# The first projection on the raw input, with the token factor applied where the results are read

**Profile.** The page is one execution under the profiler, slowest core; times in us unless marked ns, Lnnn a source line. Parts: engine busy times, 40 slices in busy tenths (PEclk is TensorE's granted clock), DMA queues, the critical chain, the costliest instruction groups (busy, mean ns, idle before and its releaser), DMA issues.

```text
span 1708.3 us, 21445 instructions
## 1 busy us (share of the span) xinstructions
PE 1687.0 (99%) x8588; PEld 1401.2 (82%) x8588; DVE 1065.2 (62%) x1779; ACT 723.3 (42%) x1155; POOL 154.8 (9%) x144
## 2 busy tenths in 40 slices
PE   8999999999999999999999999999999999999997
PEld 8877777888888888888888888889888888888886
DVE  7355557766665347745769665657554769667565
ACT  5436664322222237476423222535566533332533
POOL 2100000000000000111100000011211100000012
PEclk9999999999999999999999999999999999999998
DMA  4331012555554321221222222221322122222221
GB/s 178 116 112 50 26 50 87 201 196 194 197 197 160 111 99 75 99 84 65 75 99 92 97 90 94 96 99 50 124 99 75 49 99 99 97 91 90 93 99 50
DMA packets 31138, 177.49 MB, mean 104 GB/s; under 512 B 3677, under 2 KB 5869, under 8 KB 13886
## 3 DMA queue, kind: packets, MB, share of 16 engines
q1 hardware_dynamic: 22048, 144.71, 23.6%
q0 software_dynamic: 8608, 31.21, 5.3%
q10 hardware_dynamic: 382, 0.19, 0.0%
HBM read 171.28 MB, written 4.78 MB: 103 GB/s over the span
## 4 chain that ended last, share of the span: by engine, by line
PE 96%; DVE 2%; DMA 1%; ACT 1%; issue 0%; ACTq 0%; DVEq 0%
PE ps L640 29%; PE ps L642 29%; PE ps L641 28%; PE ps L1264 1%; PE ps L1252 1%; PE ps L875 1%; PE ps L905 1%; PE ps L838 1%; DVE h L1905 1%; PE ps L1099 1%; PE ps L897 1%; PE ps L678 1%; PE ps L870 0%; PE ps L836 0%; DMA w_raw<-in_w 0%; PE ps L849 0%
## 5 line engine op out<-in xcount | busy, mean ns | idle before, releaser
L640 PE MATMUL ps<-Xh,w_hi 128*128 128x512 f32 (+2 forms) x1760 | 667.0, 379 | 4.7 <-DVE y L1905 2.1
L642 PE MATMUL ps<-Xh,w_lo 128*128 128x512 f32 (+2 forms) x1760 | 655.7, 373 | 0.0
L641 PE MATMUL ps<-Xl,w_hi 128*128 128x512 f32 (+2 forms) x1760 | 655.6, 373 | 0.0
L1905 DVE TENSOR_TENSOR w_lo<-w_raw,w_hi 128x2048 fp32r<-128x2048 f32 (+1 forms) x161 | 312.2, 1940 | 252.1 <-ACT w_hi L1344 251.8
L640 PEld LDWEIGHTS ps<-Xh,w_hi 128*128 128x128 f32 x1760 | 331.8, 189 | 68.9 <-issue 10.8
L1344 ACT ACTIVATE w_hi<-w_raw 128x2048 fp32r<-128x2048 f32 (+1 forms) x158 | 260.5, 1652 | 294.1 <-DMA w_raw<-in_w 271.2
L641 PEld LDWEIGHTS ps<-Xl,w_hi 128*128 128x128 f32 x1760 | 332.0, 189 | 59.1 <-issue 2.6
L642 PEld LDWEIGHTS ps<-Xh,w_lo 128*128 128x128 f32 x1760 | 331.6, 188 | 57.9
L1912 DVE SCALAR_TENSOR_TENSOR cacc<-ain,vec,cacc 128x512 f32<-128x512 f32 x240 | 166.4, 764 | 0.0
L1344 ACT ACTIVATE gt<-ps 128x512 f32<-128x512 f32 x48 | 28.6, 596 | 200.7 <-PE ps L642 200.6
L640 PE MATMUL ps<-act_h,w_hi 128*128 128x512 f32 (+1 forms) x192 | 71.5, 373 | 1.7 <-DVE act_l L1905 1.7
(11 more groups left out here) (322 smaller groups left out, 2165.1 us busy)
## 6 DMA issues: line engine op xcount, KB each, us to landing
w_raw<-in_w SPq DMA_DIRECT2D x134, 1024.0 KB, 4.8
ada_w<-in_w_ada POOLq DMA_DIRECT2D x48, 512.0 KB, 4.7
bias_scratch<-brow POOLq DMA_DIRECT2D x2, 1312.0 KB, 6.6
h<-in_xT SPq DMA_DIRECT2D x4, 512.0 KB, 5.9
out<-h SPq DMA_DIRECT2D x8, 256.0 KB, 2.1
bias<-bias_scratch POOLq DMA_DIRECT2D x1, 1024.0 KB, 9.3
bias<-bias_scratch POOLq DMA_DIRECT2D x1, 512.0 KB, 7.4
cact<-in_c POOLq DMA_DIRECT2D x1, 512.0 KB, 6.5
```

The source lines that it names most:

```text
L640: nc.tensor.matmul(o_, whi, xhi, start=start, stop=False)
L641: nc.tensor.matmul(o_, whi, xlo, start=False, stop=False)
L642: return nc.tensor.matmul(o_, wlo, xhi, start=False, stop=stop)
L1905: return nc.vector.tensor_tensor(o_, a_, b_, op)
```

**Starting point.**

| what | before |
|---|---|
| median of 3 runs (lowest to highest) | 1711.81 us (1707.98 to 1712.76) |
| span of the profiled execution | 1708.3 us |
| TensorE matmul busy | 1687.0 us (99%) |
| VectorE busy | 1065.2 us (62%) |
| ScalarE busy | 723.3 us (42%) |
| TensorE's share of the chain that ended last | 96% |
| first 20 us: TensorE busy, granted clock 0 to 10 and 10 to 20 us | 7.99 and 7.68 us, 1.00 and 0.66 |

**Reference program.**

```python
def rms_norm(x, g):
    xf = x.astype(jnp.float32)
    y = xf * lax.rsqrt(jnp.mean(xf * xf, axis=-1, keepdims=True) + EPS)
    return (y * g.astype(jnp.float32)).astype(x.dtype)
...
    h = jnp.concatenate([meta, x], axis=1)        # 16 meta tokens + 512 tokens, 1024 wide
...
        hn = rms_norm(h, ln_pre_mix[layer])
        proj = jnp.einsum('bld,dc->blc', hn, w_in[layer])
...
        f_b = proj[..., OFF_VB:] + b_forget[layer].astype(proj.dtype)
        o_a = swa_sink_attention(q_a, k_a, v_a, sinks[layer], rel_bias)
        o_b = forgetting_attention(q_b, k_b, v_b, f_b)
```

**Patch.** The eight blocks of the raw input, multiplied by the gain, are split as they land, each pair beside a quarter of slot 0, which is now loaded in quarters. The projection runs on them without the token factor. The sum of squares is one matmul of 512 columns (and one of 16 for the meta tokens) inside the gate logits; its root, `Rx`, has a column per token on every partition, and VectorE takes its reciprocal, and from its diagonal the factor per partition, `ri1`. Keys and queries are multiplied by `Rx` when they are read from PSUM, values and gate logits by `ri1`. These reads move from ScalarE to VectorE, except the windowed keys, which ScalarE copies and VectorE then scales. The bias rows stand at other places among the keys tiles, and on ScalarE rows 1 and 2 are read behind the gate's logarithm.

```diff
         def _(sp):
             for i in range(4):
+                quarter = slice(i * SLOT // 4, (i + 1) * SLOT // 4)
                 sp.dma_start(h[:, 2 * i:2 * i + 2, :], a["xT"][:, 2 * i:2 * i + 2, :]).then_inc(x_in[i], 16)
+                sp.dma_start(w_raw[:, 0, quarter], a["w"][0, :, quarter]).then_inc(w0_in[i], 16)
...
+            def first_sums():
+
+                pe.wait_ge(meta_sum, 1)
+                nc.tensor.matmul(bank(5, NM), ones[:, :], accm[:, :], start=True, stop=True)
+                pe.wait_ge(sq_added, KD)
+                nc.tensor.matmul(bank(4), ones[:, :], acc[:, :], start=True, stop=True).then_inc(sum_full, 1)
+
+            warm_up(14, 4)
...
-            keys_tile(1, 0, 0)
+            keys_tile(1, 0, {}, 0)
             pe.wait_ge(logits_read, 1)
...
-            keys_tile(1, 1, 2)
+            keys_tile(1, 1, {4: 1}, 2)
             split_ready(2)
-            keys_tile(2, 0, 4)
-            keys_tile(2, 1, 6)
+            keys_tile(2, 0, {4: 3}, 4)
+            keys_tile(2, 1, {3: 5, 6: 6}, 7)
...
+            sc.wait_ge(first_in, 32)
+
+            def gained_hi(j):
+
+                sc.wait_ge(x_in[j // 2], 16)
+                act_(Xh1[:, j, NM:NM + T], h[:, j, :], ACT.Identity, scale=vec1[:, j:j + 1]).then_inc(hi_done, 1)
...
             bias_row(0)
-            keys_read(1, 0)
-            bias_row(1)
+            tf.add(2)
             sc.wait_ge(f_biased, 2)
             act_(fa[:, :, :], fx[:, :, :], ACT.Abs).then_inc(act_own, 1)
             sc.wait_ge(act_own, 1)
             act_(fa[:, :, :], fa[:, :, :], ACT.Exp, scale=-1.0).then_inc(act_own, 1)
             sc.wait_ge(act_own, 2)
             act_(fa[:, :, :], fa[:, :, :], ACT.Ln, bias=ones[:, 0:1]).then_inc(f_log, 1)
+            bias_row(1)
             bias_row(2)
-            keys_read(1, 1)
-            bias_row(3)
             slot_hi(3)
...
+            def gained_rest(j):
+
+                ve.wait_ge(hi_done, j + 1)
+                stt(Xl1[:, j, NM:NM + T], h[:, j, :], vec1[:, j:j + 1], Xh1[:, j, NM:NM + T], ALU.mult, ALU.subtract
+                    ).then_inc(lo_done, 1)
...
+            ve.wait_ge(rt_done, 1)
+            nc.vector.reciprocal(Rx[:, :], Rx[:, :]).then_inc(factor_done, 1)
+            ve.wait_ge(factor_done, 1)
+            for t in range(NB + 1):
+                n, c0 = (P, NM + t * P) if t < NB else (NM, 0)
+                nc.vector.tensor_tensor_reduce(sq[0:n, t // NB, t % NB * P:t % NB * P + n], Rx[0:n, c0:c0 + n], ident[0:n, 0:n], 1.0, 0.0, ALU.mult,
+                                               ALU.add, ri1[0:n, t:t + 1]).then_inc(ri_done, 1)
+            ve.wait_ge(va_turned, 1)
+            ve.wait_ge(pads_zero, 5)
+            ve.wait_ge(ri_done, NB + 1)
+            for t in range(NB):
+                ts(V[:, t, 0:P], bank(4, P, c0=P * t), ri1[:, t:t + 1], None, ALU.mult)
...
+            def keys_read(s, j):
...
+                        last = tt(Kb[0:DH, hd, c], bank(2 * j + half, HALF, r.start, r.stop), Rx[r, c], ALU.mult)
+                last.then_inc(bank_read[j], 1)
...
+            heads = ntab[:, :].rearrange("p (h o) -> p h o", o=1).to_broadcast([33, HEADS, P])
+            own.link(nc.vector.tensor_copy(tabb_hi[:, :, :], heads))
+            tt(tabb_lo[:, :, :], heads, tabb_hi[:, :, :], ALU.subtract).then_inc(tabb_done, 1)
+            ve.wait_ge(bank_read[0], 1)
+            for kv in range(2):
+                r = slice(DH * kv, DH * (kv + 1))
+                tt(Ka[kv][r, :], Ka[kv][r, :], Rx[r, :], ALU.mult).then_inc(ka_copied, 1)
+            keys_read(1, 0)
             ve.wait_ge(consts_in, 16 * N_CONST)
             ts(nsink[:, :], sinkb[:, :], -1.0, None, ALU.mult).then_inc(nsink_done, 1)
             slot_lo(2)
...
             ve.wait_ge(f_full, 1)
             for t in range(NB):
-                last = tt(fx[:, t, :], bank(B_O, 8, c0=32 + 8 * t), bfb[:, :], ALU.add)
+                last = stt(fx[:, t, :], bank(B_O, 8, c0=32 + 8 * t), ri1[:, t:t + 1], bfb[:, :], ALU.mult, ALU.add)
             last.then_inc(f_biased, 1)
...
             stt(ls[:, :, :], fx[:, :, :], 0.0, fa[:, :, :], ALU.min, ALU.subtract).then_inc(ls_done, 1)
+            keys_read(1, 1)
             slot_lo(3)
+            keys_read(2, 0)
+            keys_read(2, 1)
             slot_lo(4)
```

More of the change, by code:

```diff
@@ L121 @@
 SQ1, SQ2 = 5 * KD, 5 + 2 * KC + EARLY + KD
-SPREADS1 = 5
+SPREADS1, FACTORS1 = 4, 5
 SQUARES2 = 5 + KC + KD + 2
@@ L127 @@
 SUM_ORDER = (0, 1, 2, 5, 3, 4)
-OWN1, OWN2 = 130, 195
+OWN1, OWN2 = 129, 195
 BATCHES = 2 * HEADS * 2
@@ L245, in program @@
         acc = sb("acc", [P, T])
+        o_r = at[0]
         R = sb("R", [P, T])
+        Rx = sb_at("Rx", [P, NM + T], F32, o_r - 4 * NM)
         tmp = sb("tmp", [P, 2, T])
@@ L310, in program @@
         accm = sb("accm", [P, NM])
-        Rm = sb("Rm", [P, NM])
+        ri1 = sb("ri1", [P, NB + 1])
         wf = sb("wf", [P, KD, 8])
@@ L400, in program @@
         meta_in = sem("meta_in")
+        wf_in = sem("wf_in")
+        w0_in = [sem(f"w0_in{i}") for i in range(4)]
+        meta_hi = sem("meta_hi")
+        meta_lo = sem("meta_lo")
+        ri_done = sem("ri_done")
+        ka_copied = sem("ka_copied")
         logits_full = sem("logits_full")
@@ L433, in program @@
         meta_sum = sem("meta_sum")
-        meta_full = sem("meta_full")
-        meta_rt = sem("meta_rt")
         wf_ready = sem("wf_ready")
@@ L511, in _ @@
             for i in range(4):
+                quarter = slice(i * SLOT // 4, (i + 1) * SLOT // 4)
                 sp.dma_start(h[:, 2 * i:2 * i + 2, :], a["xT"][:, 2 * i:2 * i + 2, :]).then_inc(x_in[i], 16)
+                sp.dma_start(w_raw[:, 0, quarter], a["w"][0, :, quarter]).then_inc(w0_in[i], 16)
             def load(g):
                 sp.dma_start(w_raw[:, g % NBUF, :], a["w"][g, :, :]).then_inc(w_landed[g % NBUF], 16)
-            for g in range(N_SLOTS):
+            for g in range(1, N_SLOTS):
                 if g >= NBUF:
@@ L538, in _ @@
                 nc.gpsimd.memset(pad, 0.0).then_inc(pads_zero, 1)
-            pool.wait_ge(x_in[3], 16)
+            pool.wait_ge(w0_in[3], 16)
             for dst, src in ((mask, "mask"), (vec2, "vec2"), (ropec, "ropec"), (cum_tri, "cum_tri")):
@@ L721, in joined, with keys_tile @@
                 return Xh1[:, k, c], Xl1[:, k, c]
-            def keys_tile(g, j, first_row):
+            def keys_tile(g, j, rows, last_row):
                 wait_fill(fills, j)
                 for k in range(KD):
-                    if k == 4:
-                        bias_row(first_row)
+                    if k in rows:
+                        bias_row(rows[k])
                     whi, wlo = w(g, k * 2 * P + j * P)
@@ L732, in keys_tile @@
                 last.then_inc(tile_full if j == 0 else slot_done, 1)
-                bias_row(first_row + 1)
+                bias_row(last_row)
             pe.wait_ge(init_done, 1)
@@ L754, in _ @@
                 split_ready(0, k // 2)
-                for j in range(2):
+                for j, half in ((0, 1), (1, 1), (0, 0), (1, 0)):
+                    if k == 0 and (j, half) == (0, 0):
+                        pe.wait_ge(meta_lo, 1)
                     whi, wlo = w(0, k * 2 * P + j * P)
-                    for half in range(2):
-                        last = mm3(bank(2 * j + half, HALF), whi, wlo, *joined(k, half), k == 0, k == KD - 1)
-                    if k == KD - 1:
+                    last = mm3(bank(2 * j + half, HALF), whi, wlo, *joined(k, half), k == 0, k == KD - 1)
+                    if k == KD - 1 and half == 0:
                         last.then_inc(tile_full if j == 0 else slot_done, 1)
             pe.wait_ge(wf_split, 1)
-            pe.wait_ge(meta_rt, 1)
             for half in range(2):
                 for k in range(KD):
+                    if half == 0 and k == 4:
+                        first_sums()
                     last = mm3(bank(B_O + half, HALF, 0, 8), wf_hi[:, k, :], wf_lo[:, k, :], *joined(k, half),
@@ L768, in _ @@
             last.then_inc(logits_full, 1)
+            pe.wait_ge(rt_done, 1)
             pe.wait_ge(va_copied, 1)
@@ L1139, in factor_spread @@
             def factor_spread(L, c):
-                pe.wait_ge(factor_done, SPREADS1 + 2 * L + c + 1)
+                pe.wait_ge(factor_done, FACTORS1 + 2 * L + c + 1)
                 block_spread(spread_banks(L, c)[1], ri, c).then_inc(r_spread, 1)
@@ L1349, in slot_hi @@
                     return
-                sc.wait_ge(w_landed[g % NBUF], 16 * (g // NBUF + 1))
+                if g:
+                    sc.wait_ge(w_landed[g % NBUF], 16 * (g // NBUF + (1 if g % NBUF else 0)))
+                else:
+                    sc.wait_ge(w0_in[part], 16)
                 if g >= NBUF:
@@ L1383, in _ @@
             sc.dma_start(metaT[:, :, :], a["metaT"]).then_inc(meta_in, 16)
-            sc.dma_start(wf[:, :, :], a["wf"]).then_inc(meta_in, 16)
+            sc.dma_start(wf[:, :, :], a["wf"]).then_inc(wf_in, 16)
```

(136 more changed lines are left out.)

**Estimate beforehand.** TensorE, busy 99% of the span, was taken as the bound. Keys gain 6 us, the wait of about 6 us leaves some 1 us, one row costs 0.8, attention about 1 either way: 1710.5 us, range 1704 to 1717.

**Outcome.** About level: a run takes 0.32% more time than it did.

The changed kernel takes 1715.73 us (median of 5 runs, 1714.18 to 1717.09) against 1709.18 us before in the same comparison: a ratio of 1.0032 with a 95% interval of 1.0022 to 1.0043. It is slower, by 0.0032 x 1709.18 = 5.5 us; the interval is 3.8 to 7.3 us, and the two medians lie 6.6 us apart.

A forecast was written before the change was run, and what follows sets the result against it.

The forecast's parts named there:

- First matmul near 10.3 us, keys near 32 us: Start of the projection on TensorE: first real matmul 9 us earlier than 19.21 us, keys 6 us earlier than 38.02.
- the forecast's own terms, 8.9 us less 2.5 and 1.1: Start to keys: the earlier first matmul, less 2.5 us of slow clock and 1.1 us for the 512-column sum.
- `fx` near 48 us, row 1 read near 52.3, wait of about 6 us: Keys: VectorE's chain delays gate inputs, ScalarE reads row 1 behind the gate's log, TensorE waits from near 46 us.
- The five diagonals, charged with 2 us: VectorE's chain after the root: five diagonals, taken to need 2 us before the gate inputs are ready.
- The clock behind the wait costs nothing: TensorE after the row 1 wait: resumes some 1 us before its old place, with no slow clock charged.
- the unlikely way to a slower kernel: After the row 1 wait: half speed for 4 us plus late query reads, 1717 us; chance of slower 0.16.
- Reads moved to VectorE cost or give 1 us in the attention: Attention, with VectorE at 46% there: reads moved to it cost or give about 1 us.
- One more bias row after the wait, 0.8 us: Keys on TensorE: after the wait one more bias row than before is left to do, 0.8 us.

**Why the prediction was wrong.**

The prediction was no change, 1710.5 us, 1.3 us under the 1711.81 us shown before it; measured was 5.5 us more than before (ratio 1.0032, 1.0022 to 1.0043). The measured time of 1715.73 us lies in the stated range of 1704 to 1717 us, but the direction was missed.

The main cause of the slowdown is that ScalarE reads bias row 1 only behind the gate's logarithm, which hangs on the longer chain of VectorE. TensorE waits 5.35 us for this read, and 2.5 us more go to the half clock behind it. With the reads of bias rows 1 and 2 alone moved ahead of the gate, the wait and the slow stretch vanish and the kernel takes 1706.11 us, 0.998 of the kernel before (0.997 to 0.9989): the rest of the change is a gain. The prediction saw the wait. What it had wrong is what comes behind the wait: the slow clock stood in its sum at nothing, and the reads moved in the attention at about 1 us either way.

Point by point:

- *First matmul near 10.3 us, keys near 32 us.* The step was right and its size 1.3 us too good. The gain vector landed 7.3 us after its issue instead of 6.2, ScalarE started on the input at 9.31, and TensorE at 11.56 us. The loads of the input and of the first weight quarters ran beside that small load. The keys began at 33.29 us: 4.73 us gained of the 6 forecast, though the forecast's own terms, 8.9 us less 2.5 and 1.1, give 5.3 and not 6. The sum inside the logits took 1.1 us as forecast. For the slow clock at the start 2.5 us were charged. With TensorE kept busy up to the first weights the same matmul came 0.16 us earlier at 11.56 us and 2.87 us earlier at 33 us, so it cost 2.7; of the lead over the kernel before, which lost time of its own among these matmuls, it took 1.8.
- *`fx` near 48 us, row 1 read near 52.3, wait of about 6 us.* Nearly right, and in part by luck: `fx` was ready at 48.70 us, 0.7 late, but the gate's logarithm ended 3.45 us behind it and not 3.9. The five diagonals, charged with 2 us, took 1.0. Row 1 was read at 52.06, and TensorE waited 5.35 us, coming to the wait at 47.5 us where 46 was forecast. So most of what was missed at the start went into a shorter wait. TensorE resumed at 52.87 us, where the kernel before is at 53.18: 0.3 us ahead of it, not 1 us.
- *The clock behind the wait costs nothing.* This step failed. The slow clock was named only in the unlikely way to a slower kernel and left out of the sum, although the same prediction charged it for an idle time of 4 us at the start. The granted clock was 0.50 from 52.87 to 58.5 us, and filling the wait with other matmuls, with the wait left in place, gave 2.5 us back by 60 us of the trace; that kernel took 1713.72 us.
- *Reads moved to VectorE cost or give 1 us in the attention.* The sign was left open, and the cost was 2.0 us. Here it is the query reads that moved; VectorE read the values in the kernel before as well. The lag grows there in steps of 0.3 to 0.6 us, at 127, 144, 173 and 206 us. At the last three TensorE waits 0.35 to 0.43 us for tiles of the probabilities, where the kernel before has no wait. VectorE also makes the row maxima and scales the probabilities, and ScalarE's waits for these maxima grew from 11.5 to 19.4 us between 112 and 210 us. With the query reads back on ScalarE, not multiplied by the factor, the three waits are gone, the trace is 2.0 us faster in that stretch, and the kernel took 1713.14 us. How much of it is the engine and how much the multiplication is not shown.
- *One more bias row after the wait, 0.8 us.* Nearly right: the lag grew from 2.22 us in the third keys tile to 3.22 us at slot 3, one row more.

The forecast does not follow from its own last steps either: 1 us ahead, less 0.8 for the row, is a gain of 0.2 us, and 1.3 were forecast. In the same order the traces have 0.3 us ahead, less 1.0 for the row, 2.5 for the clock and 2.0 in the attention, which is 5.2 us behind.

Counted from the start the terms close as well: 7.64 us ahead at the first matmul, less 1.8 for the clock, 1.1 for the sum, 5.35 for the wait, 2.5 for the clock behind it and 2.0 in the attention is 5.1 us behind; the traces have 5.4 us at 500 us, and the many runs 5.5.

**What to carry to other kernels.**

When a start is moved forward, follow each in-order engine to the next thing that it does for the busiest one: here the 0.76 us read of a row that had been ready for 7.6 us stood behind a wait for something else, and cost 5.35 us of waiting and 2.5 us of slow clock where the lead was 4.73 us. Put the reads that free banks for the busiest engine ahead of waits for a long chain. Look behind each idle time of TensorE for a slow clock, and charge both: here the idle times of 5.70 us at the start and 5.35 us in the keys were followed by 2.7 and 2.5 us of it.

**What the runs showed that was not expected.**

- The cost of the clock behind a wait of 5.35 us was 2.5 us, nearly half of the wait again; with 5.08 us of other matmuls in it the clock stayed at 1.00.
- In the traces of two experiments, the filled wait and the query reads put back, the granted clock was 0.91 from 270 to 290 us, and 1.5 to 1.6 us of the lead went there; the kernel before and the changed kernel have 1.00 in the same stage. The cause is open.
- A load of 16 KB issued at the same time took 7.3 us to land in the changed kernel and 6.2 us before, with the input and the first weights split into eight loads instead of five ahead of it and beside it. That the split is the reason was not tried.
- The memset of two partitions of 4224 columns takes VectorE 3.58 us, more than the rest of a weight slot (2.29 us on 128 partitions and 2048 columns). A memset of 64 partitions and 512 columns took 0.48 us, so here the time went with the columns and not with the partitions.
